# Regrouped columns of the input projection, the compression with its blocks as weights, and the experts' boundary in the order of their loop

**Profile.** The page is one execution under the profiler, slowest core; times in us unless marked ns, Lnnn a source line. Parts: engine busy times, 40 slices in busy tenths (PEclk is TensorE's granted clock), DMA queues, the critical chain, the costliest instruction groups (busy, mean ns, idle before and its releaser), DMA issues.

```text
span 1818.6 us, 22205 instructions
## 1 busy us (share of the span) xinstructions
PE 1692.8 (93%) x8486; PEld 1428.0 (79%) x8486; DVE 1239.7 (68%) x978; ACT 1043.9 (57%) x925; POOL 98.1 (5%) x68
## 2 busy tenths in 40 slices
PE   6989998999889899969999999999999999999994
PEld 6978776788789787757878878878788788787783
DVE  3244556444552455558888888888888888888886
ACT  2245643434332465336777777767777777777772
POOL 0002210000000121010000000000000000000000
PEclk7569998999965899979999999999999999999997
DMA  7522244554531233558999999999999999999991
GB/s 242 161 93 93 93 166 183 185 185 140 197 106 70 94 116 107 194 186 341 382 349 379 370 352 372 360 360 381 357 378 373 347 381 367 353 385 364 374 372 59
DMA packets 69088, 471.40 MB, mean 259 GB/s; under 512 B 8034, under 2 KB 8194, under 8 KB 15136
## 3 DMA queue, kind: packets, MB, share of 16 engines
q1 hardware_dynamic: 63200, 450.79, 66.1%
q0 software_dynamic: 5824, 19.73, 4.2%
HBM read 460.00 MB, written 10.49 MB: 259 GB/s over the span
## 4 chain that ended last, share of the span: by engine, by line
PE 86%; DVE 6%; issue 3%; ACT 3%; POOL 1%; DMA 0%; DVEq 0%; ACTq 0%; SPq 0%
PE ps L634 26%; PE ps L636 26%; PE ps L635 26%; PE ps L1059 1%; ACT hi L1408 1%; PE ps L833 1%; PE ps L821 1%; DVE lo L1889 1%; POOL pbuf L548 1%; PE ps L707 1%; PE ps L851 1%; DVE x L1778 1%; DVE x L1781 1%; PE ps L807 1%; PE ps L675 1%
## 5 line engine op out<-in xcount | busy, mean ns | idle before, releaser
L1889 DVE TENSOR_TENSOR lo<-raw,hi 128x2048 fp32r<-128x2048 f32 x335 | 762.9, 2291 | 125.9 <-ACT hi L1408 125.1
L1408 ACT ACTIVATE hi<-raw 128x2048 fp32r<-128x2048 f32 x333 | 636.5, 1915 | 118.5 <-PE ps L636 118.5
L634 PE MATMUL ps<-hi,yTh 128*128 128x512 f32 x960 | 380.9, 397 | 3.7 <-DVE pbuf L2002 2.6
L635 PE MATMUL ps<-lo,yTh 128*128 128x512 f32 x960 | 374.7, 390 | 0.0
L636 PE MATMUL ps<-hi,yTl 128*128 128x512 f32 x960 | 374.6, 390 | 0.0
L1509 DVE TENSOR_TENSOR lo<-raw,hi 128x2048 fp32r<-128x2048 f32 (+3 forms) x73 | 154.4, 2123 | 146.2 <-ACT hi L1169 145.0
L1169 ACT ACTIVATE hi<-raw 128x2048 fp32r<-128x2048 f32 (+3 forms) x97 | 174.9, 1808 | 93.8 <-PE ps L636 92.7
L634 PE MATMUL ps<-hi,hTh 128*128 128x512 f32 x536 | 211.1, 394 | 3.3 <-DVE hTl L1912 1.8
L634 PEld LDWEIGHTS ps<-hi,yTh 128*128 128x128 f32 x960 | 180.6, 188 | 41.8 <-issue 2.8
L636 PEld LDWEIGHTS ps<-hi,yTl 128*128 128x128 f32 x960 | 180.6, 188 | 38.9
L636 PE MATMUL ps<-hi,hTl 128*128 128x512 f32 x536 | 209.1, 390 | 0.0
(11 more groups left out here) (228 smaller groups left out, 1640.7 us busy)
## 6 DMA issues: line engine op xcount, KB each, us to landing
raw<-in_expert_stream SPq DMA_DIRECT2D x336, 1024.0 KB, 7.2
raw<-in_stream SPq DMA_DIRECT2D x85, 1024.0 KB, 4.8
raw<-in_stream SPq DMA_DIRECT2D x4, 560.0 KB, 6.3
raw<-in_stream SPq DMA_DIRECT2D x4, 528.0 KB, 6.2
lng<-in_ln_g POOLq DMA_DIRECT2D x4, 512.0 KB, 3.9
lng<-in_ln_b POOLq DMA_DIRECT2D x4, 512.0 KB, 5.1
raw<-in_stream SPq DMA_DIRECT2D x4, 512.0 KB, 3.3
acc_rows<-qk POOLq DMA_DIRECT2D x2, 1024.0 KB, 10.5
```

Of the source, the lines that this page charges most:

```text
L634: pe.matmul(out, stat_h, mov_h, start=start, stop=False, skip_group_check=True)
L635: pe.matmul(out, stat_h, mov_l, start=False, stop=False, skip_group_check=True)
L1408: act.activation(hi[:, unit.n % CONV, :], raw[:, unit.n % RAW, :], ACT.Copy).then_inc(S.hi_ready, 1)
L1889: dve.tensor_tensor(lo[:, s, :], raw[:, unit.n % RAW, :], hi[:, s, :].bitcast(F32), ALU.subtract).then_inc(S.lo_ready, 1)
```

**Old kernel.**

| what | value |
|---|---|
| time, median of 3 | 1817.19 us (1815.24 to 1822.32) |
| the profiled execution's own time | 1820.38 us |
| its span | 1818.6 us |
| TensorE matmul busy | 1692.8 us (93%) |
| VectorE busy | 1239.7 us (68%) |
| ScalarE busy | 1043.9 us (57%) |
| chain that ended last, TensorE's share | 86% |
| DMA | 471.40 MB, mean 259 GB/s |
| mean granted clock of TensorE | 0.933 |

**Computes.**

```python
SEQ, D_MODEL, DEPTH, N_EXPERTS, TOP_K, D_FF_DENSE, D_FF_EXPERT = 256, 1024, 2, 8, 2, 2816, 3584
CMP_BLOCK, CMP_STRIDE, CMP_HIDDEN = 32, 16, 128   # 15 blocks of 32 tokens, 2 kv heads of 64

def compress_blocks(kv, pe, w1, w2):
    ...                                     # blocks: (15 blocks, 2 heads, 32 * 64)
    return jax.nn.gelu(blocks @ w1) @ w2    # w1: 2048 x 128, w2: 128 x 64

def hybrid_mixer(x, w_in, cmp_pe, cmp_w1, cmp_w2, f_bias, w_nsa_br, w_fox_br, w_o, rel_bias):
    proj = x @ w_in                         # 256 x 1024 @ 1024 x 4896
    nsa_q, nsa_kv, nsa_g, fox_qkv, fox_f, merge_g = jnp.split(proj, offsets, axis=-1)
    k_c, v_c, k_s, v_s, k_w, v_w = ...      # 128 columns each, of nsa_kv
    k_c = compress_blocks(k_c, cmp_pe[0], cmp_w1[0], cmp_w2[0])
    v_c = compress_blocks(v_c, cmp_pe[1], cmp_w1[1], cmp_w2[1])
    y_nsa = nsa_attention(q, k_c, v_c, k_s, v_s, k_w, v_w, sigmoid(nsa_g), rel_bias)
    y_fox = forgetting_attention(fq, fk, fv, log_sigmoid(fox_f + f_bias))
    g_nsa, g_fox = jnp.split(jax.nn.sigmoid(merge_g), 2, axis=-1)
    return (g_nsa * (y_nsa @ w_nsa_br) + g_fox * (y_fox @ w_fox_br)) @ w_o

def swiglu(x, w_gate, w_up, w_down):
    return (jax.nn.silu(x @ w_gate) * (x @ w_up)) @ w_down

def moe_swiglu(x, router, w_gate, w_up, w_down):
    ...                                     # gate: the two best experts of each token, softmax of their logits
    for e in range(N_EXPERTS):
        out = out + gate[..., e:e + 1] * swiglu(x, w_gate[e], w_up[e], w_down[e])
```

**Patch.**

- w_in's columns go in other groups: selected keys with window keys (both transposed), then both values with the gates and the forget column by token (288 columns), then the forgetting attention's values as one group of 512.
- In the compression the blocks (32 rows of both heads) are the stationary operand and w1 the moving one; the hidden result is turned back by two transposes.
- The bias matmuls run ahead of the first projection, for one tile of tokens; the other tile is copied from the same results. x is loaded by tile, `ident` on another queue, and ScalarE makes one small copy at the start.
- At an expert's end the next one's gates and ups both come before the last down; the rows of an expert are looked up once.

```diff
     out = w_in((C_KC, 256)) + w_in((C_Q, 512))
     out += [("nsa_cmp_w1", (L, kv), 0, CM, ((0, CMP_HID),)) for kv in range(2)]
-    out += w_in((C_KS, 256)) + w_in((C_KW, 256 + NG)) + w_in((C_FV + 256, 256 + FH))
-    out += w_in((C_FQ, 512)) + w_in((C_FK, 512)) + w_in((C_FV, 256))
+    out += w_in((C_KS, P), (C_KW, P)) + w_in((C_KS + P, P), (C_KW + P, P + NG), (C_FV + 512, FH))
+    out += w_in((C_FV, 512)) + w_in((C_FQ, 512)) + w_in((C_FK, 512))
...
     out = of(0, MOE_FIRST)
     for e in range(NE):
         out += of(e, MOE_BODY)
-        out += of(e + 1, MOE_FIRST[:2]) if e + 1 < NE else []
+        out += of(e + 1, MOE_FIRST) if e + 1 < NE else []
         out += of(e, MOE_DOWN)
-        out += of(e + 1, MOE_FIRST[2:]) if e + 1 < NE else []
     return out
...
-        SIDE = (("values_b", 4), ("queries", 4), ("cumulate", 0), ("keys", 4), ("values_a", 2),
+        SIDE = (("values", 4), ("queries", 4), ("cumulate", 0), ("keys", 4),
                 ("gate0", 4), ("gate1", 4), ("nsa_out", 2), ("gate0_later", 4))
+        ROWS = 2 * P + NG + FH
         BEFORE = 4
         CUM_AT = 2
         PRE = 8
@@ -449,7 +452,7 @@
             if u < -1:
                 return 0
-            return min(BEFORE + 2 * (u + 1), sum(n for _, n in SIDE))
+            return min(BEFORE + 2 * (u + 1) - (u >= 3) - (u >= 7), sum(n for _, n in SIDE))
...
-            sp.dma_start(ident, io["table"][:, 0:P]).then_inc(const_in, 16)
-            sp.dma_start(x[:, :, :], io["x"][0].rearrange("(t p) n -> p t n", p=P)).then_inc(x_in, 16)
+            for t in range(TT):
+                sp.dma_start(x[:, t, :], io["x"][0, t * P:(t + 1) * P, :]).then_inc(x_in[t], 16)
...
+            def turn_pe(L):
+
+                pe.wait_ge(small_in, 16 * 3 * (L + 1))
+                pe.transpose(ps[:, 5, 0:32], pe_rows[:, :], ident[0:32, 0:32]).then_inc(pe_turned, 1)
+
+            def biases():
+                pe.wait_ge(tab_set, 1)
+                pe.wait_ge(onehot_in, 32)
+                pe.matmul(ps[0:NH, 4, 0:OH_DOWN], tab, onehot[:, 0:OH_DOWN], start=True, stop=True)\
+                  .then_inc(vrow_full, 1)
+                turn_pe(0)
+
+
+                for c in range(NCP):
+                    a = OH_DOWN + OH_UP0 + P - (c * CMP_STRIDE + CMP_BLOCK - 1)
+                    mm = pe.matmul(ps[:, 6, c * NH:(c + 1) * NH], onehot[:, a:a + P], tab, start=True, stop=True)
+                mm.then_inc(cbias_full, 1)
+
             def mixer(L):
                 pe.wait_ge(split_lo, NSPLIT * L + 1)
                 project([(ps[:, v, 0:SEQ], "T", v * P, 0, True) for v in range(2)], 0, 1, NSPLIT * L + 2)
-                if L == 0:
-
-                    pe.wait_ge(tab_set, 1)
-                    pe.wait_ge(onehot_in, 32)
-                    pe.matmul(ps[0:NH, 4, 0:OH_DOWN], tab, onehot[:, 0:OH_DOWN], start=True, stop=True)\
-                      .then_inc(vrow_full, 1)
-
-                pe.wait_ge(small_in, 16 * 3 * (L + 1))
-                pe.transpose(ps[:, 5, 0:32], pe_rows[:, :], ident[0:32, 0:32]).then_inc(pe_turned, 1)
-                if L == 0:
-                    for t in range(TT):
-                        for c in range(NCP):
-
-                            a = OH_DOWN + OH_UP0 + t * P - (c * CMP_STRIDE + CMP_BLOCK - 1)
-                            mm = pe.matmul(ps[:, 6 + t, c * NH:(c + 1) * NH], onehot[:, a:a + P], tab,
-                                           start=True, stop=True)
-                    mm.then_inc(cbias_full, 1)
+                if L:
+                    turn_pe(L)
                 project([(ps[:, 2 + b // 2, (b % 2) * SEQ:(b % 2 + 1) * SEQ], "T", b * P, 0, b % 2 == 0)
                          for b in range(4)], 1, 2)
@@ -715,22 +725,25 @@
                 for v in range(2):
                     nk, wh, wl = next_unit()
                     for m in range(nk):
-                        mm = three(ps[:, v, 0:2 * NCP], wh[:, m, :], wl[:, m, :], blh[:, v, m, :], bll[:, v, m, :],
-                                   m == 0, m == nk - 1)
+                        mm = three(ps[0:2 * NCP, v, 0:CMP_HID], blh[:, v, m, :], bll[:, v, m, :], wh[:, m, :],
+                                   wl[:, m, :], m == 0, m == nk - 1)
                     used(mm)
                 step[0].n += 1
-                project([(ps[:, 2, 0:SEQ], "T", 0, 0, True)]
-                        + [(ps[:, 3, t * SEQ:t * SEQ + P], t, P, P, t == 0) for t in range(2)], 1, 1)
+                project([(ps[:, 2, b * SEQ:(b + 1) * SEQ], "T", b * P, 0, b == 0) for b in range(2)], 1, 1)
                 pe.wait_ge(gelu_set, L + 1)
+                for v in range(2):
+                    mm = pe.transpose(ps[:, 4, P + v * 2 * NCP:P + (v + 1) * 2 * NCP], hidden[:, v * P:(v + 1) * P],
+                                      ident[0:2 * NCP, 0:2 * NCP])
+                mm.then_inc(blocks_turned, 1)
+                window = project_halves([(ps[:, t, 0:ROWS], t, 0, ROWS, True) for t in range(2)], 0, 2)
+                next(window)
+
+                pe.wait_ge(gelu_turned, L + 1)
                 for g in range(NKV):
                     pe.matmul(ps[g * DH:(g + 1) * DH, 4, 0:NCP], cmpw2[:, 0, :], gkT[:, g * NCP:(g + 1) * NCP],
                               start=True, stop=True)
                 pe.matmul(ps[:, 5, 0:DH], gvT, cmpw2[:, 1, :], start=True, stop=True).then_inc(kcv_full, 1)
-                window = project_halves(
-                    [(ps[:, 0, 0:SEQ], "T", 0, 0, True)]
-                    + [(ps[:, 1, t * SEQ:t * SEQ + P + NG], t, P, P + NG, t == 0) for t in range(2)], 0, 2)
-                next(window)
                 next(window)
...
                     transposed = [(ps[:, 2 + b // 2, (b % 2) * SEQ:(b % 2 + 1) * SEQ], "T", b * P, 0, b % 2 == 0)
                                   for b in range(4)]
-                    yield from project_halves([(ps[:, 2 + t, 0:256 + FH], t, 0, 256 + FH, True) for t in range(2)],
-                                              1, 2)
+                    by_token = [(ps[:, 2 + t, :], t, 0, 512, True) for t in range(2)]
+                    yield from project_halves(by_token, 1, 2)
                     yield from project_halves(transposed, 1, 2)
                     yield from project_halves(transposed, 1, 2)
-                    yield from project_halves([(ps[:, 2 + t, 0:256], t, 0, 256, True) for t in range(2)], 1, 1)
                     for g in range(2):
                         yield from project_halves([(ps[:, 2 + t, :], t, 0, 512, True) for t in range(2)], 1, 2)
...
-            pe.wait_ge(const_in, 16)
-            pe.wait_ge(x_in, 16)
+            pe.wait_ge(ident_in, 16)
             turn_x(0, 0)
+            biases()
             mixer(0)
...
-                def meta(at, e, c0, c1):
+                def meta(e):
                     for t in range(TT):
-                        mm = pe.matmul(ps[:, 1:2, at:at + c1 - c0], pick[:, t, :], r_meta[:, t, bass.ds(e, 1), c0:c1],
+                        mm = pe.matmul(ps[:, 1:2, 0:3], pick[:, t, :], r_meta[:, t, bass.ds(e, 1), :],
                                        start=(t == 0), stop=(t == TT - 1), skip_group_check=True)
-                    return mm
+                    mm.then_inc(S.take_full, 1)
                 def body(e, last):
                     for c in range(1, CH):
@@ -1086,19 +1096,14 @@
                             if last:
                                 for t in range(TT):
-                                    pe.transpose(ps[:, 1, t * P:(t + 1) * P], pick[:, t, :], ident)
-                                for t in range(TT):
-                                    mm = pe.matmul(ps[:, 1, SEQ:SEQ + 1], pick[:, t, :], r_meta[:, t, e, 2:3],
-                                                   start=False, stop=(t == TT - 1), skip_group_check=True)
+                                    mm = pe.transpose(ps[:, 1, t * P:(t + 1) * P], pick[:, t, :], ident)
                                 mm.then_inc(S.pt_full, 1)
-                            else:
-                                meta(0, e, 0, 3).then_inc(S.meta_full, 1)
                             pe.wait_ge(S.ye_hi, e + 1)
                         if c == 2 and not last:
                             pe.wait_ge(S.pick_set, e + 2)
-                            meta(0, e, 0, 2).then_inc(S.take_full, 1)
+                            meta(e + 1)
                         if c == CH - 1 and not last:
                             pe.wait_ge(S.gathered, e * 16 + 16)
@@ -1112,11 +1117,11 @@
                         pe.wait_ge(S.xe_lo, e + 2)
                         gates_of(e, CH)
-                    down(e, CH - 1)
-                    if not last:
                         ups_of(e, CH)
+                        down(e, CH - 1)
                         turn_h(e, CH)
                         return
+                    down(e, CH - 1)
                     pe.wait_ge(S.ye_lo, 1)
                     for k in range(4):
@@ -1132,9 +1137,10 @@
                     pe.nop().then_inc(S.unit_used, RAW)
```

(112 more changed lines are left out.)

21 lines of the change are left out of this document (4 added, 17 removed).

**Estimate beforehand.** TensorE was taken to bound the kernel, in the mixers through its clock. Start 13, mixers 48 and experts 20 made 81 us, less 7 in the attention: 74 saved, so 1743 us, range 1718 to 1773.

**Effect.** The edit saved 4.4% of the run time.

The kernel after takes 1737.82 us in the median (1736.33 to 1739.28, 4 executions) against 1817.59 us before (1815.24 to 1822.32): a ratio of 0.9558, 95% interval 0.9537 to 0.9579. The profiled execution has a span of 1736.6 us, 82.0 us less than before, and a mean granted clock of 0.959 against 0.933. TensorE's matmul busy time is 1620.6 us against 1692.8 us, and its share of the span is 93% in both: the kernel is still bound where it was.

What follows compares the result with a forecast made beforehand.

Steps and rivals of the forecast that it cites:

- the start: Start of the kernel: half the bias matmuls go, the rest move into the wait for first weights; 13 us saved.
- the experts: Expert loop: ups ahead of the last down cover seven of eight waits for h, about 20 us saved.
- a clock that stays up: Mixers: clock stays up through the compression, the stretch to the attention halves; some 33 us a layer, several taken back.
- The slot was put at half: Compression: 96 products remain, 128 columns against a 32-column load; if a slot halves, about 8 us saved.
- The strongest case for slower: Mixers: clock kept at 0.50, doubled slots, starved attention add 50 us a layer: 1884 us; slower had chance 0.02.
- The step that failed: Mixers: regrouping w_in saves 24 slots in the first keys unit, 24 in the window's two; about 9 us a layer.
- dependencies met sooner in the attention: Attention: a deduction of 7 us from the summed savings of 81 us, leaving 74.
- its lower end: Mixers at the low clock: 17 us a layer, about 9 from regrouping and about 8 from the compression's halved slots.

**Why the prediction was right, and where it was not.**

Forecast were 1743 us, in a range of 1718 to 1773; measured are 1737.82 us, against 1817.59 us before. The sum comes close, and the terms for the start and the experts held in size. In the mixers, where most of the time was to be gained, the net came out near by errors that cancel in part.

The main cause. The largest part of the gain, 49.4 of the 82.0 us of the span, lies in the two mixers, and it is the compression's: with blocks as weights and 128 columns moving, its 96 products a layer take 5.8 us instead of 16.9 us, and TensorE's granted clock no longer falls to 0.50 (1.2 GHz) in it but is 1.00 (2.4 GHz) from there through the keys and half of the window. The kernel after with w_in's columns in their old groups, so with the compression alone changed in the mixers, shortens them by 51.5 us against the kernel before (24.3 and 27.2). Putting the old compression back into the kernel after cost 28.1 us; moving its 32 columns four times over, at the same number of products, won 17.3 us of these back by the clock alone.

The clock and the slot (the distance from one product's start to the next), point by point. The prediction said that the clock falls while the 128x32 products run, and leaned to a value between a clock that stays up (33 us a layer) and one that doesn't (17 us), 24 a layer. The clock stayed up through the compression, the keys and half of the window. It fell once more in the first layer, to 0.66 between 55 and 60 us, behind the 32 products of the compressed scores, which move 16 columns. The traces show what lowered it in the compression: not idleness, since TensorE was busy for the whole of the windows in which it fell, but the 32-column products; with 128 columns behind the same 128-column load it stayed at 1.00.
The page "TensorE: Matmul & The Clock Gate" of the Trainium skill, in its section "Part 1: The HAM clock gate", has the same two levels and says that the default is the throttled one, which activity releases; the traces agree with the two levels, and with a release while the first projection runs, from 0.21 us between products to 0.12 us. But the fall inside the compression came without idleness, at a busy time of 10.00 us in 10.

The slot was put at half, and measured 0.06 us at the full clock against 0.11 us. The same page of the Trainium skill, in its section "LDWEIGHTS (loading the stationary operand)", puts the time of a load in proportion to the columns loaded, whatever the rows; the trace agrees as far as the distance of products shows it: behind a load of 128 columns it is 0.11 to 0.12 us whether 32, 128 or 256 columns move, at the low clock 0.21 us whether 33 or 128 rows are loaded, and behind a 32-column load 0.06 us with 128 columns moving. The strongest case for slower, in which a 128-column product takes twice the slot, is thereby excluded.

The step that failed: that the regrouping saves 24 slots in the keys unit and 24 in the window, 9 us a layer. The slots do go: with the new compression in both, the stretch ahead of the attention is 5.1 us shorter in the first layer and 6.1 us in the second with the new groups than with the old ones. But the sparse attention behind it is 9.5 and 7.8 us longer, the forgetting attention 2 us shorter in each, and the kernel after with the old groups took 1736.13 us, so the regrouping is worth nothing at the end. The longer attention is not TensorE waiting out its lead. With the old groups it took 81.8 to 83.5 us and with the new ones 91.2 to 94.6 us, in both layers of every kernel measured (three with the old groups, five with the new), whether the first layer's first scores came at 68.5, 98.8 or 106.2 us with the old groups, or at 62.5, 67.0 or 73.4 us with the new. What grew with the new groups is 7.3 us of waiting for probabilities in each layer, where the old ones have 5.2 us in three shorter waits, and 5.0 us in each for banks that a sigmoid empties. The chain of conversions and softmax that the probabilities wait for is the same in both; with the old groups TensorE has pieces of the projection to move meanwhile (up to 92.1 us, where with the new ones it stops at 85.0 us). Whether the groups or the new order of their halves is to blame stays open. Regrouping gained only where the clock had fallen: with the old compression in place the regrouped second mixer still took 13.7 us less than before (228.7 against 242.4), since 256- and 288-column products bring the clock back where the old keys and window, two products in three of 128 or 152 columns, leave it at 0.50. The two remedies cure the same fault, and their gains do not add.

The size of the mixers. Forecast were 48 us, less 7 for dependencies met sooner in the attention, so 41 net; measured are 49.4 net. Both terms were too small. Ahead of the attention 30.3 and 32.3 us were gained, 62.6 and not 48, close to the 33 a layer that the prediction named for a clock that stays up and did not choose; the sparse attention took 11.1 and 7.7 us back, 18.8 and not 7, and 2.8 us a layer came behind it. That 24 a layer is near the 24.3 and 27.2 us of the compression alone is luck: 9 of the 17 us at its lower end were to come from the regrouping, which brought nothing.

The start. Forecast were 13 us, measured 13.4 us, for partly other reasons. With half the biases gone and x sooner, but the remaining biases still behind the first projection, the compression began 9.1 us sooner than before; moving them into the wait for the first weights gave the other 4.3 us. The prediction had put 1 us on x and the copy table, but with the remaining biases behind it the first projection began 3.2 us sooner (14.18 us against 17.33 us), a lead that the moved biases then fill, as they hold it until 17.55 us. In time the move was worth 3.1 us by the medians (1740.91 us with the biases put back behind the first projection), which is not clear of noise, and 2.8 us by the spans of the two traces.

The experts. Forecast were 20 us for seven of eight waits for h; the loop gained 21.7 us between its first and last turn of h, the rest up to the end gave 2.1 us back, and with the old order alone put back the kernel took 1755.73 us, 17.9 us more. That step held.

**What to carry to other kernels.**

Read the granted clock beside the busy share: a stretch in which TensorE is 100% busy can run at half clock, and it can then be the shape of the products, not a wait, that has to change; put the operand with few columns on the stationary side and let the long one move. Where several changes cure one low-clock stretch, expect the gain of one of them, not the sum. And when slots are saved by putting the work in other pieces, look at where the pieces fall in the stage behind, and what TensorE has left to do while that stage waits for others: here 5 to 6 us saved ahead of the attention came back as 8 to 10 us of a longer attention. To tell this from a stage that only waits for others, compare its length in runs that reach it at different times.

**What the runs showed of the hardware that was not expected.**

- Doing four times the work can be faster: 96 products a layer of 128 instead of 32 moved columns behind the same loads took the kernel from 1765.96 to 1748.70 us.
- Other products with few moved columns went with a fall as well, with TensorE busy throughout. In the kernel before, the last 34 of the 64 bias products (8 columns, behind loads of 128) are 0.21 us apart, and the clock is at 0.51 in the window that they share with the first of the queries' products:

```profile
30.00:40.00 10.00, 10.00 (x48) 9.97 (x48) 0.75 (x2) 2.40 (x6) 0.00 (x0) 0.51 0.49 50
```

- The clock's recovery depended on what ran: at 0.50, products of 256 columns brought it back to 1.00 (after 17 of them in the keys unit behind the old compression put back into the kernel after, after 14 in the queries' projection of the kernel before), while the keys and window units with 128 and 152 columns in two products of three stayed at 0.50 from 67 us up to the attention in the kernel before. The same units, entered at 1.00, kept it at 1.00 up to the compressed scores (the kernel before with the new compression alone, from 528 us in its second layer); behind these 16-column products it fell to 0.54 and stayed low up to the attention.
- In one run, the kernel before with the new compression alone, TensorE stopped for 3.9 us in the middle of a unit with no wait that the profile shows, at a DMA share of 0.88 to 0.95, and the first mixer's compression-to-merge stretch took 202.2 us instead of the 186.0 us of the run with the same mixer and a sooner start. Its cause is open, and whether the stop is all of those 16 us was not separated.
